# Order of rounds and transposes on TensorE in a mixture-of-experts stage

### What is the reference?

```python
D_MODEL, SEQ, N_EXPERTS, TOP_K, D_FF_EXPERT = 1024, 256, 8, 2, 2816

def swiglu(h, w_gate, w_up, w_down):
    return (jax.nn.silu(h @ w_gate) * (h @ w_up)) @ w_down

def moe_swiglu(h, w_router, w_gate, w_up, w_down):
    logits = jnp.einsum('bsd,de->bse', h, w_router, preferred_element_type=jnp.float32)
    top_val, top_idx = lax.top_k(logits, TOP_K)
    top_w = jax.nn.softmax(top_val, axis=-1)
    gates = jnp.sum(jax.nn.one_hot(top_idx, N_EXPERTS, dtype=jnp.float32) * top_w[..., None],
                    axis=-2).astype(h.dtype)
    out = jnp.zeros_like(h)
    for e in range(N_EXPERTS):
        out = out + gates[..., e:e + 1] * swiglu(h, w_gate[e], w_up[e], w_down[e])
    return out
```

### What does the change do?

The rounds of every half run 0, 1, 2. The three turns of a chunk are taken apart: that of round 0 follows round 1 of the second half, that of round 1 follows round 2, and that of round 2 follows round 0 of the next chunk. Turns use the two PSUM banks 6 and 7 in alternation, at the same offset. In the down phase the loops over `f` and over rounds change places, so that each `f` runs through rounds 0, 1, 2 before the next. The turn back of the gates and the `give` matmuls of the previous group follow single rounds, and a gather of the next group follows every second `f` where two had followed every second `u`. The waits of ScalarE, VectorE and the DMA queue are renumbered to the new order, and VectorE copies one turned round after the next product.

```diff
--- before.py
+++ after.py
@@ -1680,10 +1680,8 @@
         "picked", "gated", "gathered", "hg", "up", "silu", "g", "turned", "a", "backs", "back", "down",
         "y_act", "y_dve", "given", "x")}
     wait = lambda eng, name, n: eng.wait_ge(sem[name].sem, n)
-    up_at = lambda g, c, half, r: 6 * (CHUNKS * g + c) + 3 * half + (r + half) % 3 + 1
-    ROUND_ORDER = (2, 0, 1)
+    up_at = lambda g, c, half, r: 6 * (CHUNKS * g + c) + 3 * half + r + 1
     nth = lambda g, c, r: 3 * (CHUNKS * g + c) + r
-    g_at = lambda g, c, r: nth(g, c, (r + 1) % 3) + 1
     with nc.Block() as block:
         @block.sync
         def _(sp):
@@ -1692,7 +1690,7 @@
                     break
                 g, n = divmod(i, GROUP_UNITS)
                 if n < 8 * CHUNKS:
-                    wait(sp, "up", up_at(g, n // 8, n // 4 % 2, 2 - n // 4 % 2))
+                    wait(sp, "up", up_at(g, n // 8, n // 4 % 2, 2))
                 else:
                     wait(sp, "down", KF // 2 * g + (n - 8 * CHUNKS) // 4 + 1)
                 sp.dma_start(k.ring[:, k.slot(i), :], k.a["weights"][k.unit + i + RING]).then_inc(k.w_in[k.slot(i)], 16)
@@ -1716,12 +1714,12 @@
                 mm.then_inc(sem["gathered"].sem, 1)
 
             def turn(g, c, r):
-                wait(pe, "g", g_at(g, c, r))
-                if c:
-                    wait(pe, "a", nth(g, c - 1, max(r, 1)) + 1)
+                n = nth(g, c, r)
+                wait(pe, "g", n + 1)
+                if c or r >= 2:
+                    wait(pe, "a", n - 1)
                 for i in range(2):
-                    mm = pe.transpose(ps[:, 6 + r // 2, S * (r % 2) + i * P:S * (r % 2) + (i + 1) * P],
-                                      moe.G[:, r, i * P:(i + 1) * P], k.ident)
+                    mm = pe.transpose(ps[:, 6 + n % 2, i * P:(i + 1) * P], moe.G[:, r, i * P:(i + 1) * P], k.ident)
                 mm.then_inc(sem["turned"].sem, 1)
 
             def turn_back(g):
@@ -1749,52 +1747,52 @@
                 for c in range(CHUNKS):
                     for half in range(2):
                         w = {}
-                        for r in ((0, 1, 2), (2, 0, 1))[half]:
+                        for r in range(3):
                             if half == 0 and c:
-                                wait(pe, "g", g_at(g, c - 1, r))
+                                wait(pe, "g", nth(g, c - 1, r) + 1)
                             elif half == 0 and g and r == 0:
                                 wait(pe, "y_act", g)
                             for e, *_ in ROUNDS[r]:
-                                if e not in w:
+                                if r < 2:
                                     w[e] = weights(g, 2 * c + half, e)
                             for kk in range(4):
                                 kt = 4 * half + kk
-                                if c == 0 and r == 2 * half:
+                                if c == 0 and r == 0:
                                     wait(pe, "hg", KD * g + kt + 1)
                                 for e, first, n, at in ROUNDS[r]:
                                     mm = pe.matmul(ps[at:at + n, r, :], lhsT=moe.Hg[:, kt, FIRST * e + first:FIRST * e + first + n],
                                                    rhs=w[e][:, kk * WIDE:(kk + 1) * WIDE], start=kt == 0, stop=kt == KD - 1,
                                                    skip_group_check=True)
                             mm.then_inc(sem["up"].sem, 1)
-                            if half == 0 and r == 1 and c:
-                                for back in range(3):
-                                    turn(g, c - 1, back)
-                                if c == BACK:
-                                    turn_back(g)
-                                if g and c <= 4:
-                                    give(g - 1, 2 * c - 2)
-                                    give(g - 1, 2 * c - 1)
+                            if half == 0 and r == 0 and c:
+                                turn(g, c - 1, 2)
+                            if half == 0 and r == 1 and c == BACK:
+                                turn_back(g)
+                            if half == 0 and r and g and 1 <= c <= 4:
+                                give(g - 1, 2 * c - 3 + r)
+                            if half == 1 and r:
+                                turn(g, c, r - 1)
                 wait(pe, "back", 3 * (g + 1))
                 for u in range(KF // 2):
                     w = [weights(g, KF + u, e) for e in range(4)]
-                    wait(pe, "a", nth(g, u, 2) + 1)
-                    for r in ((0, 1, 2), (2, 0, 1))[u % 2]:
-                        for f in (2 * u, 2 * u + 1):
+                    for f in (2 * u, 2 * u + 1):
+                        if f % 2 == 0:
+                            wait(pe, "a", nth(g, u, 2) + 1)
+                        for r in range(3):
                             for half in range(2):
                                 if f == 0 and half == 1:
-                                    wait(pe, "g", g_at(g, CHUNKS - 1, r))
+                                    wait(pe, "g", nth(g, CHUNKS - 1, r) + 1)
                                 at = (f % 2) * D + half * 512
                                 for e, first, n, to in ROUNDS[r]:
                                     mm = pe.matmul(ps[to:to + n, 3 - 3 * half + r, :], lhsT=moe.A[:, f, r, to:to + n],
                                                    rhs=w[e][:, at:at + 512], start=f == 0, stop=f == KF - 1,
                                                    skip_group_check=True)
-                        if u == 0 and r == 1:
-                            for back in range(3):
-                                turn(g, CHUNKS - 1, back)
-                    mm.then_inc(sem["down"].sem, 1)
-                    if g + 1 < groups and u in (2, 4, 6, 8):
-                        gather(g + 1, u - 2)
-                        gather(g + 1, u - 1)
+                        if f % 2:
+                            mm.then_inc(sem["down"].sem, 1)
+                        if f == 2:
+                            turn(g, CHUNKS - 1, 2)
+                        if g + 1 < groups and f % 2 == 0 and 4 <= f < 4 + 2 * KD:
+                            gather(g + 1, f // 2 - 2)
             for o in range(KD):
                 give(groups - 1, o)
 
@@ -1808,10 +1806,11 @@
             hg(0)
             for g in range(groups):
                 for c in range(CHUNKS):
-                    for r in ROUND_ORDER:
+                    for r in range(3):
+                        n = nth(g, c, r)
                         wait(act, "up", up_at(g, c, 1, r))
-                        if c or g:
-                            wait(act, "turned", nth(g, c - 1, r) + 1)
+                        if n >= 3:
+                            wait(act, "turned", n - 2)
                         act.activation(moe.G[:, r, :], ps[:, r, 0:S], ACT.Silu).then_inc(sem["silu"].sem, 1)
                         if c == BACK and r == 0:
                             wait(act, "backs", g + 1)
@@ -1847,9 +1846,9 @@
                 ins.then_inc(sem["gated"].sem, 1)
 
             def copy(g, c, r):
-                wait(dve, "turned", nth(g, c, max(r, 1)) + 1)
-                dve.tensor_copy(moe.A[:, 2 * c:2 * c + 2, r, :],
-                                ps[:, 6 + r // 2, S * (r % 2):S * (r % 2) + S].rearrange("p (f n) -> p f n", f=2))\
+                n = nth(g, c, r)
+                wait(dve, "turned", n + 1)
+                dve.tensor_copy(moe.A[:, 2 * c:2 * c + 2, r, :], ps[:, 6 + n % 2, 0:S].rearrange("p (f n) -> p f n", f=2))\
                    .then_inc(sem["a"].sem, 1)
 
             def take(g, o):
@@ -1863,16 +1862,16 @@
             for g in range(groups):
                 for c in range(CHUNKS):
                     if c:
-                        for r in range(3):
-                            copy(g, c - 1, r)
+                        copy(g, c - 1, 2)
                     if g and 1 <= c <= 4:
                         take(g - 1, 2 * c - 2)
                         take(g - 1, 2 * c - 1)
-                    for r in ROUND_ORDER:
-                        wait(dve, "silu", g_at(g, c, r))
+                    for r in range(3):
+                        wait(dve, "silu", nth(g, c, r) + 1)
                         dve.tensor_tensor(moe.G[:, r, :], ps[:, r, S:2 * S], moe.G[:, r, :], ALU.mult).then_inc(sem["g"].sem, 1)
-                for r in range(3):
-                    copy(g, CHUNKS - 1, r)
+                        if r:
+                            copy(g, c, r - 1)
+                copy(g, CHUNKS - 1, 2)
                 if g + 1 < groups:
                     pick(g + 1)
                     gated(g + 1)
```

### What did one profiled run look like?

One profiled execution on the slowest core, in us unless ns is written; L12 is line 12 of the kernel. 1 busy time (PEld: TensorE's weight loads), 2 busy tenths in 40 slices (PEclk: granted clock), 3 DMA queues, 4 the chain that ended last, 5 costly groups with the idle time before them and its releaser, 6 DMA issues. The chain is left out here.

```text
span 3396.2 us, 55035 instructions
## 1 busy us (share of the span) xinstructions
PE 3149.0 (93%) x24450; PEld 1936.3 (57%) x24450; DVE 1034.7 (30%) x2279; ACT 590.4 (17%) x1334; POOL 225.4 (7%) x198
## 2 busy tenths in 40 slices
PE   7999996899999999899988999999898888888998
PEld 5888784633333333354765544444644777777887
DVE  4355015311000110032163333410313555551560
ACT  1010012200000000041243200000202443432100
POOL 0000000000000000000121100000001222130000
PEclk8999997899999999989989899999798999898999
DMA  9778841179998899811002133333211000004340
GB/s 376 301 277 344 323 161 58 56 295 385 382 374 351 349 390 393 355 38 62 2 1 112 50 149 124 124 118 142 73 39 52 14 25 14 14 3 187 124 149 13
DMA packets 88495, 577.08 MB, mean 170 GB/s; under 512 B 9536, under 2 KB 15936, under 8 KB 20672
## 3 DMA queue, kind: packets, MB, share of 16 engines
q1 hardware_dynamic: 84800, 568.27, 42.9%
q10 hardware_dynamic: 3456, 5.24, 0.4%
HBM read 567.19 MB, written 6.29 MB: 169 GB/s over the span
## 5 line engine op out<-in xcount | busy, mean ns | idle before, releaser
L267 PE MATMUL ps<-H,ring 128*128 128x256 f32 (+1 forms) x2480 | 807.9, 489 | 15.6 <-ACT H L557 8.9
L267 PEld LDWEIGHTS ps<-H,ring 128*128 128x128 f32 x2480 | 481.1, 195 | 339.8 <-issue 300.1
L267 PE MATMUL ps<-W,ring 128*128 128x256 f32 (+1 forms) x1616 | 498.4, 470 | 12.1 <-DVE W L2916 8.0
L1765 PE MATMUL ps<-ring,W 128*32 128x512 f32 (+1 forms) x2816 | 461.4, 594 | 1.7 <-ACT H L1824 1.7
L267 PEld LDWEIGHTS ps<-W,ring 128*128 128x128 f32 x1616 | 308.8, 192 | 204.1 <-issue 174.1
L1765 PEld LDWEIGHTS ps<-ring,W 128*32 128x32 f32 (+1 forms) x2816 | 142.5, 123 | 306.6 <-issue 304.0
L1788 PE MATMUL ps<-ring,W 128*64 128x512 f32 (+1 forms) x1408 | 231.1, 594 | 0.0
L2046 DVE SCALAR_TENSOR_TENSOR W<-ps,vec,W 128x189 f32<-128x189 f32 (+3 forms) x396 | 173.2, 437 | 14.0
L1788 PEld LDWEIGHTS ps<-ring,W 128*64 128x64 f32 (+1 forms) x1408 | 70.9, 123 | 156.9 <-issue 156.9
L3441 POOL TENSOR_TENSOR ring<-ring 128x512 f32<-128x512 f32 x96 | 124.6, 1314 | 527.7 <-DVE ring L3465 460.0
L1873 DVE TENSOR_TENSOR H<-ps,H 128x256 f32<-128x256 f32 x66 | 28.0, 424 | 303.2 <-ACT H L1815 303.2
(11 more groups left out here) (429 smaller groups left out, 3220.3 us busy)
## 6 DMA issues: line engine op xcount, KB each, us to landing
ring<-weights SPq DMA_DIRECT2D x528, 1024.0 KB, 7.7
rkv<-W ACTq DMA_DIRECT2D x16, 256.0 KB, 2.0
ring<-rkv SPq DMA_DIRECT2D x8, 512.0 KB, 3.6
X<-tokens SPq DMA_DIRECT2D x2, 1024.0 KB, 8.8
ring<-rw_tiles SPq DMA_DIRECT2D x8, 256.0 KB, 2.7
rkv<-W ACTq DMA_DIRECT2D x8, 128.0 KB, 2.5
ring<-rkv SPq DMA_DIRECT2D x8, 128.0 KB, 3.6
out<-X SPq DMA_DIRECT2D x8, 128.0 KB, 1.9
```

Source lines behind the costliest of these rows:

```text
L267: mm = pe.matmul(out(o), lhsT=k.ring[:, k.slot(at), p * P:(p + 1) * P], rhs=rhs(kk), start=kk == 0, stop=kk == kt - 1)
L1765: mm = pe.matmul(ps[at:at + n, r, :], lhsT=moe.Hg[:, kt, FIRST * e + first:FIRST * e + first + n], rhs=w[e][:, kk * WIDE:(kk + 1) * WIDE], ...
```

### How long did it take before?

| what | value |
|---|---|
| time, median of 3 | 3395.41 us (3395.25 to 3398.0) |
| profiled execution, its own time | 3398.0 us |
| its span | 3396.2 us |
| PE busy | 3149.0 us, 93% of the span |
| PE weight loads busy | 1936.3 us, 57% |
| DVE, ACT, POOL busy | 1034.7, 590.4, 225.4 us |
| L1765 (up phase) matmuls, as recorded | 2816, 461.4 us |
| L1788 (down phase) matmuls, as recorded | 1408, 231.1 us |
| HBM read | 567.19 MB |

### Did it help?

New time over old: 1.0076, so slower.

| | before | after |
|---|---|---|
| time, median | 3395.33 us (3393.85 to 3398.0, 4 runs) | 3423.23 us (3420.56 to 3423.77, 4 runs) |
| ratio after/before, of the means of all executions | | 1.0076, 95% interval 1.0061 to 1.009 |
| span of the profiled execution | 3396.2 us | 3417.5 us |
| expert stage, start of the first up matmul to start of the last down matmul | 731.9 us | 759.2 us |
| changes of tile shape in TensorE's instructions of the stage, the one into its first up matmul included | 98 | 280 |

The account below looks back on a forecast made before the run. The prediction took TensorE's own instruction stream to bound the kernel. It added 182 changes of tile shape at 0.145 us, 26 us, to 3395 us and forecast 3422 us, range 3408 to 3440.

Parts of the forecast that it names:

- What bounds the stage: Expert stage: TensorE's own stream sets the time, PE busy 712.30 of 714 us at clock 1.00, DMA share 0.93.
- strongest way to another result: Expert stage: weights pace PE's stream, drains fall into slack, time stays at 3395 us; same given 0.07.
- The price of one change: TensorE's tile shape changes: 0.16 us from 32 to 64 columns, 0.145 us taken for each, read from weight loads.
- The count: Added shape changes: 108 in the up phase, 64 in the down phase, about 10 from separated turn back and gives; together 182.
- The turns find their data: Up phase turns: each product has a 3.4 us round before its turn; Silu and product follow within about 1 us.
- The one term that was off: All added shape changes on PE: 182 x 0.145 = 26 us, which nothing else covers.

### Why was the prediction right?

The change made the kernel 27.9 us slower (3395.33 to 3423.23 us, ratio 1.0076, interval 1.0061 to 1.009); the forecast was 3422 us. By the means of all executions, from which the ratio is taken, it is 25.8 us. The cause of the loss is the number of times that TensorE changes the shape of its tiles. In the expert stage the instructions pass between 64-column tiles, 32-column tiles and whole-array matmuls 98 times before and 280 times after, and the stage grew from 731.9 to 759.2 us: 27.3 us, 0.150 us for each of the 182 added changes. Five kernels that took the change apart, with 21 to 148 added changes, gave 0.145 to 0.152 us for each, whichever part of the stage they were in.

- **What bounds the stage.** The forecast took TensorE to be the limit, since it was busy for 712.30 of 714 us at a granted clock of 1.00 before. It held: after, it is busy for 712.31 of the same 714 us at 1.00, and works through fewer instructions in them (4176 against 4345). The DMA share went from 0.93 to 0.89, so the transfers had room to wait and gave none of the loss back. That was the strongest way to another result, that the weights pace the stage and the lost time disappears in slack. Exchanging the two loops of the down phase alone, with the order of everything in the up phase kept, put it aside: the stage grew by 8.7 us and the kernel took 3402.18 us (ratio 1.0024, 1.0015 to 1.0033), where slack would have swallowed it. The last down phase grew too, from 115.7 to 120.3 us, though the DMA share is 1.00 there before.
- **The price of one change.** The forecast took 0.145 us, read from the weight loads of the trace before by stepping over a change. The measured mean over the 182 is 0.150. The idle time that stands beside the loads would have misled: it is 0.81 to 0.84 us at a change against 0.28 to 0.30 otherwise, 0.5 more, but the next two loads then come at once, and only 0.12 to 0.16 us of it is lost to the stream. Sums of that idle time mislead in another way: ahead of the loads of the up and down matmuls it even fell, from 304.0 and 156.9 us to 285.5 and 169.3, since a part of it moved to the loads of the transposes of the product, where it rose from 17.8 to 54.2 us.
- **What the time of a change goes to.** A matmul is recorded with 592 ns, yet in a run of one shape the next starts 0.43 us later, so by the records, whose ends are modelled, about 0.16 us of each overlaps with the next. The price of a change, 0.12 to 0.16 us by direction, is near that overlap: the picture is that the array finishes before it takes the other shape. The recorded starts bear this out in part only. The first matmul of the new shape starts 0.53 to 0.54 us behind the one ahead of it, still 0.05 to 0.06 us inside its 592 ns, and the rest of the price comes one step later, where 0.45 us (32 columns) or 0.48 us (64 columns) pass in place of 0.43. The Trainium skill, "TensorEngine Tiling (Array Packing)", section "Key Properties", says that changing the tiling mode, and not just the tile, drains TensorE. The traces here agree in that every change costs time, 0.15 us in the mean. A whole-array transpose between two tiled rounds is two such changes: 64 columns, two transposes, 64 columns lost 0.30 us beside the transposes' own time (in the trace after, 1.80 us from load to load, less 1.29 for three steps and 0.21 for the transposes). That the lost time is the draining itself is argued from these numbers; no run separates it from what else the engine may do at such a place.
- **The count.** The forecast counted 182 more changes, 118 of them in the up phase and 64 in the down phase, and the traces hold as many. With only the up phase of the change the stage grew by 17.8 us (3415.34 us), which leaves 9.5 us for the 64. With only the order of rounds of the up phase, 44 more changes, it grew by 6.4 us (3401.61 us). The other 11.4 us of the up phase belong to 74 changes that come from taking apart the turns, the turn back of the gates and the `give` matmuls.
- **The turns find their data.** The forecast said that Silu and product of a round are done before its turn comes, and PE waits for neither at any turn: its only wait in the stage is one of 1.7 us at the beginning of the second group, as before. Ahead of one turn that starts at 841.39 us in the trace after, Silu started at 838.08 and the product ended at 838.91. At all 84 places of that trace where a whole-array instruction follows a tiled matmul, it starts 0.53 or 0.54 us behind it, so none hides a wait. The splitting of the turns costs by the changes around them, and by nothing else that the traces show. What the separated turns give, VectorE's copies spread out and done earlier, is off the limit and worth nothing here.
- **That nothing but the shape matters.** Two kernels with the same f-by-f order of the down phase differ only in whether the rounds alternate 0, 1, 2 and 2, 0, 1. Alternating has 119 changes, a stage of 735.1 us and 3398.52 us in all; not alternating has 158, 740.6 and 3402.18 us. Putting the halves outside the rounds in that phase, 246 changes, brought 753.3 us and 3419.0 us: most of the loss of the whole change, from an edit that moves no transpose of the up phase. The change also gives the turns two PSUM banks in alternation, which was not tried alone; the kernels without this gave 0.145 to 0.152 us for a change and those with it 0.150 and 0.151, which leaves it about 1 us at most.

The one term that was off is small: at 0.145 us the sum was 26 us, and the stage grew by 27.3.

The range of 3408 to 3440 us was wider than the mechanism needed. The rest of the program varies by some microseconds between executions (outside the stage the two profiled executions differ by about 6 us, which is why their spans differ by 21.3 and not by 27.3), and it is this, not the price of a change, that limits how well the sum can be checked by the time alone; the stage lengths check it to within a microsecond.

### What carries over to other kernels?

Where TensorE sets the time and the work mixes column tiles of different widths or whole-array transposes with tiled matmuls, count the places in its instruction order where the shape changes, and order the rounds so that equal shapes meet (end one pass with the shape that begins the next, put transposes together and at a border where the shape changes anyway). Price one such place by stepping over it in the timeline, from a load ahead of it to a load some steps behind, less the steady steps; an idle time in front of it overstates the loss threefold or more. A finer interleaving that gives the other engines their data earlier is worth nothing while the engine at the limit never waits for them.

### What did the runs show of the hardware?

- The direction matters a little. From 32 to 64 columns 0.16 us is lost, 1.45 us for three steps that take 1.29 in a run of one shape. From 64 to 32 it is less. The timeline of the weight loads around such a change in the down phase of after:

```profile
1380.06 0.14 PEld L1787 LDWEIGHTS ps<-ring,W 128*64 128x64 f32 x2 [0.29 <-issue]
1381.01 0.16 PEld L1787 LDWEIGHTS ps<-ring,W 128*32 128x32 f32 x8 [0.81 <-issue]
1381.47 0.13 PEld L1787 LDWEIGHTS ps<-ring,W 128*32 128x32 f32 x4 [0.30 <-issue]
```

From 1380.06 to 1381.47 lie three steps, 1.41 us in place of 1.29: 0.12 us.

- In a run of one shape the weight loads do not show in the pace: two of 64 columns or four of 32 come every 0.43 us, and in both cases a round of eight steps takes 3.4 us.
